# Local attention's turned tiles copied ahead of the next exponentials, the B C corner in its group's own bank, and dt's chain one step later

**Trace summary.** The page is one execution under the profiler, slowest core; times in us unless marked ns, Lnnn a source line. Parts: engine busy times, 40 slices in busy tenths (PEclk is TensorE's granted clock), DMA queues, the critical chain, the costliest instruction groups (busy, mean ns, idle before and its releaser), DMA issues.

```text
span 1649.9 us, 31659 instructions
## 1 busy us (share of the span) xinstructions
PE 1609.8 (98%) x12862; PEld 1562.9 (95%) x12862; DVE 1119.6 (68%) x2419; ACT 931.8 (56%) x2030; POOL 164.5 (10%) x161
## 2 busy tenths in 40 slices
PE   9999999999999999999999999999999989999998
PEld 9999999999999999999989999987898889999997
DVE  7555578786656877575378765676367876788862
ACT  5444365565435764465466543556675876566652
POOL 4000000000000000001100000102332643100000
PEclk9999999999999999999999999999999999999999
DMA  9555555555555555554265655733353335555551
GB/s 292 164 176 167 182 163 179 154 179 172 160 179 176 170 171 161 176 179 126 72 200 173 185 176 178 203 119 99 112 178 121 103 100 166 188 169 188 181 169 44
DMA packets 260257, 266.04 MB, mean 161 GB/s; under 512 B 4787, under 2 KB 259073, under 8 KB 260112
## 3 DMA queue, kind: packets, MB, share of 16 engines
q1 hardware_dynamic: 258576, 260.72, 50.1%
q0 software_dynamic: 1536, 3.29, 0.8%
HBM read 262.90 MB, written 1.09 MB: 160 GB/s over the span
## 4 chain that ended last, share of the span: by engine, by line
PE 85%; DVE 7%; ACT 6%; issue 1%; DVEq 0%; ACTq 0%
PE ps L969 53%; PE ps L971 26%; DVE wl L2132 2%; ACT wh L1447 1%; ACT SP L1248 1%; DVE CY L2220 1%; PE ps L733 1%; PE ps L576 0%; ACT EX L1388 0%; ACT EX L1385 0%; ACT EX L1384 0%; PE ps L753 0%; DVE R L1757 0%; DVE XC L1723 0%; DVE swMX L1918 0%
## 5 line engine op out<-in xcount | busy, mean ns | idle before, releaser
L2132 DVE TENSOR_TENSOR wl<-raw,wh 128x512 fp32r<-128x512 f32 (+1 forms) x968 | 640.7, 710 | 318.0 <-ACT wh L1447 312.2
L1447 ACT ACTIVATE wh<-raw 128x512 fp32r<-128x512 f32 (+1 forms) x1004 | 553.8, 612 | 197.7 <-PE ps L969 193.1
L969 PE MATMUL ps<-XH,wh 128*128 128x258 f32 (+3 forms) x2464 | 621.0, 288 | 4.0 <-ACT XH L1073 3.5
L971 PE MATMUL ps<-XH,wl 128*128 128x258 f32 (+3 forms) x2464 | 616.1, 286 | 0.0
L969 PEld LDWEIGHTS ps<-XH,wh 128*128 128x128 f32 x2464 | 468.1, 190 | 9.3 <-issue 6.5
L971 PEld LDWEIGHTS ps<-XH,wl 128*128 128x128 f32 x2464 | 467.4, 190 | 0.2
L969 PE MATMUL ps<-XL,wh 128*128 128x258 f32 (+3 forms) x2464 | 333.4, 287 | 0.1
L969 PEld LDWEIGHTS ps<-XL,wh 128*128 128x128 f32 x2464 | 315.2, 189 | 2.2 <-issue 1.4
L971 PE MATMUL ps<-HH,wl 128*128 128x272 f32 (+1 forms) x704 | 172.9, 283 | 0.0
L969 PE MATMUL ps<-HH,wh 128*128 128x272 f32 (+1 forms) x704 | 172.9, 284 | 0.0
L971 PEld LDWEIGHTS ps<-HH,wl 128*128 128x128 f32 x704 | 132.4, 188 | 0.0
(11 more groups left out here) (448 smaller groups left out, 2113.9 us busy)
## 6 DMA issues: line engine op xcount, KB each, us to landing
raw<-in_ffn_wg SPq DMA_DIRECT2D x44, 1024.0 KB, 5.3
raw<-in_ffn_wu SPq DMA_DIRECT2D x44, 1024.0 KB, 5.4
raw<-in_w_in SPq DMA_DIRECT2D x33, 1024.0 KB, 5.3
raw<-in_ffn_wd SPq DMA_DIRECT2D x32, 1024.0 KB, 5.2
raw<-in_w_ffn_in SPq DMA_DIRECT2D x22, 1024.0 KB, 5.1
raw<-in_ffn_wd SPq DMA_DIRECT2D x16, 768.0 KB, 4.6
raw<-in_conv_w_in SPq DMA_DIRECT2D x12, 1024.0 KB, 5.2
raw<-in_kv_w SPq DMA_DIRECT2D x8, 1024.0 KB, 5.4
```

Of the source, the lines that this page charges most:

```text
L969: mm = e.matmul(o, hi[:, k, c], xk, start=begin, stop=stop)
L971: e.matmul(o, lo[:, k, c], xk, start=False, stop=False)
L1447: e.activation(wh[u.n % NH][:, c], raw[u.n % NR][:, c], ACT.Copy).then_inc(s_hi, 1)
L2132: e.tensor_tensor(wl[u.n % NR][:, c], raw[u.n % NR][:, c], wh[u.n % NH][:, c].bitcast(F32), ALU.subtract).then_inc(s_lo, 1)
```

**Starting point.**

- median of 3 runs: 1648.15 us (1646.78 to 1651.79)
- profiled execution, its own time: 1651.67 us
- span of its trace: 1649.9 us
- TensorE matmul busy: 1609.8 us (98%)
- VectorE busy: 1119.6 us (68%)
- ScalarE busy: 931.8 us (56%)
- GpSimd busy: 164.5 us (10%)
- mean granted clock of TensorE: 0.993

**Reference program.**

```python
u = rmsnorm(h, norm_w)
z, xbc, dt_raw, q, k, v, g_ssd, g_att = split_cols(u @ w_in, IN_WIDTHS)
xbc = silu(causal_dwconv(xbc, conv_w, conv_b))
xs, bm, cm = split_cols(xbc, (SSD_INNER, SSD_GROUPS * SSD_STATE, SSD_GROUPS * SSD_STATE))
dt = softplus(dt_raw + dt_bias) * valid              # 32 heads
cs = cumsum(dt * -exp(a_log))                        # in chunks of 128
cb = einsum('bclgn,bcsgn->bcgls', cm, bm)            # 4 groups: the B C products
y = ssd_chunked(xh, dt, a, bm, cm)                   # uses cb, exp of differences of cs
# local attention, 16 heads of 64, window 128, plus 16 meta tokens and a sink
s = q @ k.T * scale + rel_bias                       # masked to the window
p = softmax([s_meta, s_band, sink])
att = p_meta @ v_meta + p_band @ v_band
merged = sigmoid(g_ssd + gb[0]) * (norm(y, z) @ w_ssd_branch) + sigmoid(g_att + gb[1]) * (att @ w_attn_branch)
```

**Modification.** In a round of local attention, ScalarE's copies of the second head's turned tile and of bank 7 now come ahead of the exponentials, which move one step later into the copies' step; VectorE's reciprocals and GpSimd's division move one step later as well. In the B C products the 16x16 corner is written behind its group's other columns in the same bank (its columns 402 to 417), and a group waits until the group two before it was read, not the one before. dt's chain, from its transposes on, comes one step later on TensorE, ScalarE and VectorE, and the plan has one step more ahead of local attention.

```diff
-    P.queue(18)
+    P.queue(19)
     P.rate, P.credit = 4.2, 0.0
...
         tr.then_inc(s_vt, 1)
         yield
-        yield from idle(4)
+        yield from idle(5)
         e.wait_ge(s_dt, 1)
...
         for g in range(4):
             b, Bm, Cm = 4 + g % 2, BC[:, g, :], BC[:, 4 + g, :]
             e.wait_ge(s_cz, 4 + g + 1)
-            if g:
-                e.wait_ge(s_cbm, 2 * g)
+            if g > 1:
+                e.wait_ge(s_cbm, 2 * (g - 1))
...
-            e.matmul(PS[7][0:16, 0:16], Bm[:, 256:272], Cm[:, 256:272], start=True, stop=True).then_inc(s_cb1, 1)
+            e.matmul(PS[b][0:16, NEX:NEX + 16], Bm[:, 256:272], Cm[:, 256:272], start=True, stop=True).then_inc(s_cb1, 1)
...
@@ act_swa
         if r:
             act_swa_turned(e, r, 0)
         yield
+        yield
+        if r:
+            act_swa_turned(e, r, 1)
+            e.wait_ge(s_t7, 8 + r)
+            e.activation(PT1[:], src3(PS[7][:, :], 2), ACT.Copy).then_inc(s_p7, 1)
         if r < 8:
             e.wait_ge(s_nm, 8 + r + 1)
...
             e.activation(ES[:], ES[:], ACT.Exp).then_inc(s_ex, 1)
-        yield
-        if r:
-            act_swa_turned(e, r, 1)
-            e.wait_ge(s_t7, 8 + r)
-            e.activation(PT1[:], src3(PS[7][:, :], 2), ACT.Copy).then_inc(s_p7, 1)
         yield
...
@@ dve_dt
-        yield from idle(3)
+        yield from idle(4)
         e.wait_ge(s_dtt, 2)
...
@@ dve_heads
-            e.scalar_tensor_tensor(out=CBM[0:16, g, NEX:], in0=PS[7][0:16, 0:16], scalar=0.25,
+            e.scalar_tensor_tensor(out=CBM[0:16, g, NEX:], in0=PS[b][0:16, NEX:NEX + 16], scalar=0.25,
...
@@ pool_steps
-        yield from idle(19 + 1 + 1 + 18)
+        yield from idle(19 + 1 + 1 + 19)
         for r in range(9):
-            yield from idle(3)
+            yield from idle(4)
             if r < 8:
...
                                     RC[0:n, :, q:q + 1].to_broadcast([n, 2, c1 - c0]), ALU.mult).then_inc(s_pn, 1)
-            yield
             yield
             yield
```

**After the run.** About level: a run takes 0.19% less time than it did.

The changed kernel takes 1645.64 us (median of 20 runs, 1643.96 to 1648.81) beside 1648.84 us before (20 runs, 1646.26 to 1651.98) on the same chips: a ratio of 0.9981, 95% interval 0.9975 to 0.9988. By the ratio that is 3.1 us less (2.0 to 4.1), faster beyond the measurement's uncertainty, but inside 0.3%, and less than half of what was forecast. The profiled execution took 1645.38 us.

A forecast was written before the change was run, and what follows sets the result against it. TensorE was taken to bound the kernel, busy 1609.8 of 1649.9 us. Gains of 3.1, 3.5 and 2 to 3 us sum to 9 us, less 1 or 2 us possibly taken back: 1640.5 us, range 1635 to 1647.5.

The forecast's parts named there:

- the likeliest claim: Whole kernel: the changed kernel is faster by more than 0.3%, chance 0.68.
- B C corner: B C products: the second group no longer waits 2.3 us for the first group's bank; gain 3.5 us.
- The half microsecond: B C products: the third group may still wait about half a microsecond once the second goes at once.
- Local attention: Rounds of local attention: six waits for the turned tile's copy, 4.4 us, go; gain 2 to 3 us after new waits.
- the new waits for the division: Local attention: TensorE waits for GpSimd's later division, about 1 us in the last round, shorter in others; 2.2 us left for them.
- dt's chain: TensorE's 2.3 us wait for VectorE's sum of dt shrinks to 0.9 us, too short for a clock fall; gain 3.1 us.
- The clock: Behind the waits for dt's sum and in the B C products: a lowered granted clock loses about 1.7 us each.
- The SSD stage: Stage behind the changed places, with VectorE's convolutions on the chain of waits: may take back 1 or 2 us.
- The other side: Local attention: later division costs 1 to 2 us every round and the clock falls in several; 1654 us, slower chance 0.06.

**Why the prediction was right in part and wrong in its sum.**

The main cause of the outcome: the B C products bring the whole gain, and the other two parts together bring nothing that shows. With the B C corner in its group's bank and nothing else changed, the kernel took 0.9982 of the time before (0.9973 to 0.9990), 3.0 us less; the whole change took 0.9981, 3.1 us less. Local attention's part did not remove its waits but moved them, from the turned tiles' copies (4.4 us) to GpSimd's division (0.8 us before, 5.7 us after). Most of what is missing was lost by the later step of VectorE's reciprocals and GpSimd's division: with these two put back to their old step and all else of the change kept, the kernel took 1642.18 us, 0.9956 of the time before, 4.1 us faster than the change as made. The forecast was 8 to 9 us less, 1640.5 us; 1645.64 us were measured, within the range of 1635 to 1647.5, but the likeliest claim, faster by over 0.3%, did not come about.

- **B C corner, forecast 3.5 us: the mechanism right, the size in part by luck.** The second group's wait of 2.3 us for the first group's bank vanished, and the 3.0 us measured for this part alone (1.6 to 4.5) hold the forecast. The half microsecond that was left for the third group did not come. But the 2.3 us and the 1.7 us of clock were read from one profile, of an execution 2.8 us above the median. In the three other profiles with the old corner TensorE waited 1.4 us there, the clock stayed at 1.00, and it took 7.35 us from the first group's first matmul to the last group's, not 9.4; with the new corner it takes 5.4. How often either occurs over many executions is open.
- **Local attention, forecast 2 to 3 us of gain: a step that failed, the new waits for the division, put at 2.2 us.** The copies' waits went to none, as forecast, but 4.9 us of new waits came in their place. The forecast let the whole chain of exponentials, reciprocals and division move by one step, 1.4 us, let TensorE come 0.8 us sooner, and looked at the last round, whose slack of 1.1 us between the division's end and the turn (TensorE's transposes of the divided tiles) it changed into a wait of about 1 us; 1.26 us were measured there. In rounds two and three, which had 4.3 and 3.3 us of this slack, it left only shorter waits, and 1.04 us came in each. A step of this stretch is longer than 1.4 us: a round of six steps took 10.8 us in the kernel before, from round two to eight. And the time from the end of a round's exponentials until TensorE was ready for the turn shrank by 2.8 to 3.8 us in these rounds.

  On top of that, in five of eight rounds a weight's low part on VectorE (what ScalarE's rounding of that weight leaves over, and so behind it) came between the exponentials' end and the reciprocals, 1.35 us where the other three rounds have 0.23. The kernel before bore such a delay (1.36 to 1.90 us) in its last four rounds with 1.1 to 2.2 us of slack left; the changed kernel has no slack for it. With reciprocals and division at their old step, the waits for the division fell to 1.7 us. With only the reciprocals and the division moved later in the old kernel, the time did not change (1.0002, 0.9993 to 1.0011): its rounds had 1 to 4 us of slack, all but the first. And with local attention's part put alone into the old kernel, it took 1.0019 (1.0010 to 1.0028), as all eight rounds waited, 10.3 us together.
- **dt's chain, forecast 3.1 us: a step that failed too, as a term was missing.** The wait for dt's sum shrank to 0.8 us, where 0.9 was forecast, and the clock behind it stayed at 1.00. But there was 0.6 us of new wait for the product dt times A, and the step more moves all of local attention by one step against the stream of weights, which was not priced. With dt's chain alone the first wait for the division grew from 0.8 to 2.6 us, those for the copies from 4.4 to 5.3, and the time was the same as before (1.0001, 0.9992 to 1.0010).
- **The clock, forecast 1.7 us back at each of two places: only partly there.** The profile before was of an execution of 1651.67 us, 2.8 us above the median of 1648.84, and its clock had fallen at three places between dt's chain and the B C products. Its trace and that of the changed kernel differ by 6.3 us in span, twice the difference of the medians: 1.5 us up to the first group of the B C products, 4.1 us from there to the last group, 0.8 us behind it. In the eight kernels profiled, the fall behind dt's wait went with the wait (mean clock 0.91 in 1076 to 1096 us in all four with a wait of 2.3 us, 1.00 in all four with 0.8 us), but the whole change has one at the first division instead, 0.73 over 6 us. How often each fall occurs over many executions the profiles don't tell.
- **The SSD stage, forecast to take 1 or 2 us back: it did not.** From the last group's first matmul of the B C products to the end the trace has 397.3 us before and 396.5 after. TensorE's waits for the squares of the gated norm are 0.7 us longer there (3.8 and 4.5 us), but they are 4.5 us in two kernels with the old B C corner too, so the change is not shown to be the reason.
- **The other side, 1654 us from waits of 1 to 2 us in every round and falls of the clock:** local attention's part alone took 1653.53 us, and all its rounds waited, 0.8 to 2.3 us each. That the numbers meet is luck in part: the clock did not fall in these rounds (1.00 from 1096 to 1192 us), and the gains of the other two parts, which the 1654 us took in, were not in that kernel. In the whole change three of eight rounds did not wait, those in which the reciprocals start 0.23 us after the exponentials.

**What to carry to other kernels.**

When an operation is moved a step later in a woven stream, look up what else runs in the step that now lies ahead of it on that engine: a small operation on the path behind a bulk one costs the bulk one's wait too. Follow the whole chain to the engine that bounds the kernel, here copies, exponentials, reciprocals, division, turn: a wait taken away at one link comes back at the next if the links behind it were moved by the same amount, and two delays that fit into the slack singly may not fit together. Put a small operation that others wait for at the step where its input arrives and let its engine stand for it if that engine has idle time: here VectorE stood for it in every round, 1.77 us in the first, and the kernel gained 4 us.

**What the runs showed of the hardware.**

Single executions of one kernel differ by more than this change, and by TensorE's clock: of 33 of the kernel before, the largest group, of eleven, lies at 1647.5 to 1647.8 us with a mean granted clock of 0.995, others at 1649.4 to 1650.4 with 0.994 and 1651.7 to 1651.9 with 0.993, steps of about 2 us. One fall costs as much: 0.66 over 5 us behind dt's wait is 1.7 us. A wait of 2.3 us was not always followed by a fall. Behind dt's sum it was, in all four profiles that had that wait. At the first division 2.32 us left the clock at 1.00 up to 1126 us in two kernels (local attention's part alone, later reciprocals alone), and 2.58 us left it at 1.00 for the 9 us behind (1108 to 1117 us) in a third (dt's chain alone), whose clock fell only after a later wait of 1.61 us for a copy (0.51 from 1117 to 1120 us). In two others 2.15 us (the whole change) and 2.58 us (the same without local attention's part) were followed by 0.50 from 1109 to 1112 us. What decides between them stays open.

The same division took between 1.91 and 2.82 us, by what VectorE did meanwhile. In the changed kernel's last round VectorE had only one short operation beside it, with one input from PSUM:

```profile
1180.97 0.38 DVE L1896 TENSOR_TENSOR AL<-ps,AH 128x258 fp32r<-128x258 f32 x1
1181.13 1.91 POOL L2501 TENSOR_TENSOR SP<-SP,swRC 128x544 f32<-128x544 f32 x3 [4.67 <-DVE swRC L1939]
```

In its first round low parts of weights, with both inputs from SBUF, ran at the division's start and end, and it took 2.71 us; with the reciprocals at the old step, two low parts lay inside the division, which took 2.81 us, while the two took 2.68 us together instead of about 1.3. The Trainium skill's page "SBUF — State Buffer" (section "SBUF: two separate sides") says that VectorE instructions with two inputs in SBUF and GpSimd instructions that read SBUF hold one pair of ports in turn, each for its whole length; these lengthenings on both sides agree with it, 0.8 to 0.9 us on the division and 1.4 us on the two low parts.
